# Last expert's down product split by columns into three stages, and the output stored in four pieces

### Which function is being tuned?

```python
def rms_norm(x, g):
    xf = x.astype(jnp.float32)
    y = xf * lax.rsqrt(jnp.mean(xf * xf, axis=-1, keepdims=True) + RMS_EPS)
    return (y * g.astype(jnp.float32)).astype(x.dtype)
...
    def expert_block(args):
        xb, e = args
        return (jax.nn.silu(xb @ w_gate[e]) * (xb @ w_up[e])) @ w_down[e]
...
    y = ybuf[dest] * sg[:, None].astype(x.dtype)
    out = jax.ops.segment_sum(y, stok, num_segments=n)
...
def reference(x, g_mix, ...):
    for l in range(DEPTH):
        h = rms_norm(x, g_mix[l])
        x = x + hybrid_mixer(h, ...)
        h = rms_norm(x, g_ffn[l])
        if l % 2 == 0:
            x = x + swiglu(h, ...)
        else:
            x = x + moe_swiglu(h, ...)
    return rms_norm(x, g_final)
```

### Which lines change?

The 1024 columns of the last expert's down product are divided into stages of 512, 256 and 256 columns (`STAGES`), each in a bank of its own. Units 16 to 21 of the last expert do all columns as before, with the second 512 written as two pieces of 256. Units 22 and 23 are both kept in the ring and walked stage by stage: stage 0 of both units, stage 1 of both, then the combination of stage 0, stage 2 of unit 22, the combination of stage 1, stage 2 of unit 23, and the combination of stage 2. ScalarE and VectorE round, add, and take squares of each stage as its data comes; the sums of squares go to six cells, which a reduction adds at the end. Unit 23 is rounded in one piece. The table for the root is loaded earlier, the gain is multiplied into the lower 512 columns ahead of the norm, and each engine finishes one half of the columns for both tiles of tokens. The output leaves in four pieces of 256 KB, two started by SyncE and two by ScalarE, where it left in two of 512 KB, both started by SyncE.

```diff
-LAST_PART = 7 * 256
+STAGES = ((0, 512), (512, 256), (768, 256))
 A_BANK = (6, 7, 6, 0, 1, 2)
 G_BANK = (3, 4, 5, 3)
 C_BANK = ((4, 5), (3, 6))
+LAST_A_BANK = (6, 7, 6, 0, 1, 5)
+Y_BANK = (6, 7, 2)
+STAGE_BANK = ((4, 5), (3, 0), (1, 6))
...
+def stage_pieces(uu, stage, quarters=11):
+
+    q0, out = quarters * uu, []
+    for q in range(q0, q0 + quarters):
+        if q % 4 in ((0, 1), (2,), (3,))[stage]:
+            if out and stage == 0 and q % 4 == 1 and out[-1][1] == q // 4:
+                out[-1] = out[-1][:4] + (512,)
+            else:
+                out.append(((q - q0) * 256, q // 4, (q % 4) // 2, (q % 2) * 256, 256))
+    return out
...
-            for t in range(T):
-                sp.wait_ge(f_out[t], 1)
-                sp.dma_start(out_t[:, t, :], xg_ffn[:, t, :]).then_inc(out_done, 16)
-            sp.wait_ge(out_done, 16 * T)
+            sp.wait_ge(f_low, 1)
+            sp.dma_start(out_t[:, 0, 0:512], xg_ffn[:, 0, 0:512]).then_inc(out_done, 16)
+            sp.wait_ge(f_high, 1)
+            sp.dma_start(out_t[:, 0, 512:], xg_ffn[:, 0, 512:]).then_inc(out_done, 16)
+            sp.wait_ge(out_done, 16 * 2 * T)
...
-                if first_part:
-                    nc.scalar.activation(whi[:, s, 0:first_part], slot[:, 0:first_part], ACT.Copy).then_inc(last_hi, 1)
-                nc.scalar.activation(whi[:, s, first_part:], slot[:, first_part:], ACT.Copy).then_inc(hi_ready, 1)
+                nc.scalar.activation(whi[:, s, :], slot, ACT.Copy).then_inc(hi_ready, 1)
...
+            def y_hi_stage(stage, done):
+
+                c0, wd = STAGES[stage]
+                nc.scalar.activation(y_hi[:, c0 // P:(c0 + wd) // P, :],
+                                     ps[:, Y_BANK[stage], 0:wd].rearrange("p (k n) -> p k n", n=P),
+                                     ACT.Copy).then_inc(done, 1)
+
+            def stage_squares(p, stage, t, added, count):
+
+                c0, wd = STAGES[stage]
+                act.wait_ge(added, count)
+                if p or stage or t:
+                    act.wait_ge(f_ss, 6 * p + 2 * stage + t)
+                c = 36 + 3 * t + stage
+                nc.scalar.activation(yb[:, c0:c0 + wd], xs[:, t, c0:c0 + wd], ACT.Square,
+                                     accum_out=small[:, c:c + 1]).then_inc(f_ss, 1)
+
+            def last_down(p):
+                act.wait_ge(stage_done, 2 * p + 1)
+                y_hi_stage(0, m_yhi)
+                nc.scalar.activation(small[:, 31:32], small[:, 30:31], ACT.Sqrt).then_inc(act_step, 1)
+                act.wait_ge(stage_done, 2 * p + 2)
+                y_hi_stage(1, sb_hi)
+                stage_squares(p, 0, 0, c_added, 4 * NE * (p + 1) - 3)
+                stage_squares(p, 0, 1, c_added, 4 * NE * (p + 1) - 2)
+                stage_squares(p, 1, 0, sb_added, 2 * p + 1)
+                act.wait_ge(unit_used, U_MOE + NE * U_EXPERT * (p + 1))
+                y_hi_stage(2, m_yhi)
+                stage_squares(p, 1, 1, sb_added, 2 * p + 2)
+                stage_squares(p, 2, 0, c_added, 4 * NE * (p + 1) - 1)
+                stage_squares(p, 2, 1, c_added, 4 * NE * (p + 1))
...
-            nc.scalar.activation(small[:, 31:32], small[:, 30:31], ACT.Sqrt).then_inc(act_step, 1)
+                act.wait_ge(f_ss, 12)
+
+            act.wait_ge(eps_ready, 1)
+            act.wait_ge(f_v, 1)
+            nc.scalar.activation(small[:, 20:22], small[:, 42:44], ACT.Sqrt, bias=small[:, 44:45],
+                                 scale=1.0 / D).then_inc(f_sd, 1)
+            act.wait_ge(f_r, 1)
+            act.wait_ge(f_xg, 2)
             for t in range(T):
-                act.wait_ge(c_added, 4 * NE - 2 + 2 * t)
-                if t:
-                    act.wait_ge(f_ss, t)
-                nc.scalar.activation(yb[:], xs[:, t, :], ACT.Square, accum_out=small[:, 16 + t:17 + t]).then_inc(f_ss, 1)
-            act.wait_ge(f_v, 1)
-            nc.scalar.activation(small[:, 20:22], small[:, 18:20], ACT.Sqrt).then_inc(f_sd, 1)
-            act.wait_ge(f_r, 1)
-            act.wait_ge(xg_ready, 4 * 4 + 1)
-            nc.scalar.activation(xg_ffn[:, 0, :], xg_ffn[:, 0, :], ACT.Copy, scale=small[:, 24:25]).then_inc(f_out[0], 1)
+                nc.scalar.activation(xg_ffn[:, t, 0:512], xg_ffn[:, t, 0:512], ACT.Copy,
+                                     scale=small[:, 24 + t:25 + t]).then_inc(f_low, 1)
+            act.wait_ge(f_low, 2)
+            act.dma_start(out_t[:, 1, 0:512], xg_ffn[:, 1, 0:512]).then_inc(out_done, 16)
+            act.wait_ge(f_high, 2)
+            act.dma_start(out_t[:, 1, 512:], xg_ffn[:, 1, 512:]).then_inc(out_done, 16)
...
-                    if last and i == U_EXPERT - 1:
-
-                        s, (_, slot, _) = (base + i) % RING, raw_slot(base + i)
-                        first = slice(0, LAST_PART)
-                        dve.wait_ge(last_hi, k0 // NE + 1)
-                        nc.vector.tensor_tensor(wlo[:, s, first], slot[:, first], whi[:, s, first].bitcast(f32),
-                                                ALU.subtract).then_inc(last_lo, 1)
-                        split(base + i, off, start=LAST_PART)
-                    elif not (last and i >= U_EXPERT):
+                    if not (last and i >= U_EXPERT):
                         split(base + i, off)
...
+            def y_lo_stage(stage, seen, count, done):
+
+                dve.wait_ge(seen, count)
+                c0, wd = STAGES[stage]
+                part = slice(c0 // P, (c0 + wd) // P)
+                nc.vector.tensor_tensor(y_lo[:, part, :],
+                                        ps[:, Y_BANK[stage], 0:wd].rearrange("p (k n) -> p k n", n=P),
+                                        y_hi[:, part, :].bitcast(f32), ALU.subtract).then_inc(done, 1)
+
+            def stage_add(stage, t, filled, count, added):
+
+                dve.wait_ge(filled, count)
+                c0, wd = STAGES[stage]
+                src = ps[:, STAGE_BANK[stage][t], 0:wd]
+                xpart = xs[:, t, c0:c0 + wd]
+                nc.vector.scalar_tensor_tensor(xpart, src, gate[:, t, NE - 1:NE], xpart,
+                                               ALU.mult, ALU.add).then_inc(added, 1)
+
+            def gained_low(t, added, count):
+
+                dve.wait_ge(added, count)
+                nc.vector.tensor_tensor(xg_ffn[:, t, 0:512], xs[:, t, 0:512], gain[:, 0:512], ALU.mult).then_inc(f_xg, 1)
+
+            def last_down(p):
+                c = 4 * NE * (p + 1)
+                y_lo_stage(0, m_yhi, 2 * NE * (p + 1) - 1, m_y)
+                y_lo_stage(1, sb_hi, p + 1, sb_lo)
+                stage_add(0, 0, c_filled, c - 3, c_added)
+                stage_add(0, 1, c_filled, c - 2, c_added)
+                dve.wait_ge(gainf_in, 16)
+                gained_low(0, c_added, c - 3)
+                stage_add(1, 0, sb_filled, 2 * p + 1, sb_added)
+                stage_add(1, 1, sb_filled, 2 * p + 2, sb_added)
+                y_lo_stage(2, m_yhi, 2 * NE * (p + 1), m_y)
+                stage_add(2, 0, c_filled, c - 1, c_added)
+                stage_add(2, 1, c_filled, c, c_added)
+                gained_low(1, c_added, c)
...
-            nc.vector.tensor_tensor(xg_ffn[:, 0, :], xs[:, 0, :], gain[:], ALU.mult).then_inc(xg_ready, 1)
-            dve.wait_ge(f_ss, 2)
-            nc.vector.tensor_scalar(small[:, 18:20], small[:, 16:18], 1.0 / D, 1e-6, ALU.mult, ALU.add).then_inc(f_v, 1)
+            dve.wait_ge(f_ss, 6)
+            sums = small[:, 36:42].rearrange("p (t j) -> p t j", t=T)
+            nc.vector.tensor_reduce(small[:, 42:44], sums, op=ALU.add, axis=AX.X).then_inc(f_v, 1)
+            dve.wait_ge(f_v, 1)
+            flink(nc.vector.tensor_scalar(small[:, 18:20], small[:, 42:44], 1.0 / D, 1e-6, ALU.mult, ALU.add))
             dve.wait_ge(f_sd, 1)
             inverse_root(small[:, 18:20], small[:, 20:22], small[:, 24:26], small[:, 26:28], flink, f_r)
             dve.wait_ge(f_r, 1)
-            nc.vector.scalar_tensor_tensor(xg_ffn[:, 1, :], xs[:, 1, :], small[:, 25:26], gain[:],
-                                           ALU.mult, ALU.mult).then_inc(f_out[1], 1)
+            for t in range(T):
+                nc.vector.scalar_tensor_tensor(xg_ffn[:, t, 512:], xs[:, t, 512:], small[:, 24 + t:25 + t], gain[:, 512:],
+                                               ALU.mult, ALU.mult).then_inc(f_high, 1)
...
-            def flat_unit(n, pieces, hi, lo, banks, tiles, is_first, is_last, off=0, passes=None):
+            def flat_unit(n, pieces, hi, lo, banks, tiles, is_first, is_last, off=0, own_third=False):
 
                 s = n % RING
-                if passes is None:
-                    pe.wait_ge(lo_ready, off + (n + 1))
-                else:
-                    pe.wait_ge(last_lo, passes)
+                pe.wait_ge(lo_ready, off + (n + 1))
                 for c in sorted({pc[1] for pc in pieces}):
                     row = [pc for pc in pieces if pc[1] == c]
```

(135 more changed lines are left out.)

### What does the profiler show before the change?

How to read it: one execution, slowest core, us unless ns; L and a number is a source line. 1 busy time by engine, 2 the same in 40 slices (tenths; PEclk the granted TensorE clock), 3 DMA queues, 4 the chain that set the end, 5 groups by cost and what they waited for, 6 DMA issues and landing times.

```text
span 1266.1 us, 17626 instructions
## 1 busy us (share of the span) xinstructions
PE 1239.3 (98%) x7233; PEld 1123.6 (89%) x7233; DVE 919.9 (73%) x614; ACT 792.7 (63%) x642; POOL 0.2 (0%) x4
## 2 busy tenths in 40 slices
PE   7999999999999999999999999999999999999996
PEld 7999999999999988888888888888888888888884
DVE  5555544545564578878878878878888888887885
ACT  5474534333556477667767767767767767776774
POOL 0000000000000000000000000000000000000000
PEclk9999999999999999999999999999999999999999
DMA  9654655554454659989999999999998999999991
GB/s 299 192 168 138 208 200 183 183 183 132 136 162 135 229 179 362 356 310 361 353 331 332 370 332 338 362 336 321 359 359 319 357 349 312 363 352 328 344 362 81
DMA packets 108879, 350.59 MB, mean 277 GB/s; under 512 B 6304, under 2 KB 66080, under 8 KB 100640
## 3 DMA queue, kind: packets, MB, share of 16 engines
q1 hardware_dynamic: 108832, 349.92, 77.4%
HBM read 348.85 MB, written 1.05 MB: 276 GB/s over the span
## 4 chain that ended last, share of the span: by engine, by line
PE 95%; DVE 2%; ACT 1%; issue 1%; DMA 0%; SPq 0%; DVEq 0%; ACTq 0%
PE ps L919 92%; PE ps L1227 2%; PE ps L1005 1%; DVE wlo L583 1%; DMA raw<-in_w_in_dram 0%; PE ps L1157 0%; ACT whi L335 0%; PE ps L1034 0%; ACT yb L362 0%; ACT pT L417 0%; PE ps L1066 0%; ACT z L398 0%; DVE xs L831 0%; ACT whi L342 0%; PE ps L1256 0%
## 5 line engine op out<-in xcount | busy, mean ns | idle before, releaser
L583 DVE TENSOR_TENSOR wlo<-raw,whi 128x2816 fp32r<-128x2816 f32 (+1 forms) x246 | 734.6, 2986 | 290.0 <-ACT whi L342 150.2
L335 ACT ACTIVATE whi<-raw 128x2816 fp32r<-128x2816 f32 x195 | 498.2, 2555 | 243.8 <-PE ps L919 243.8
L919 PE MATMUL ps<-whi,hThi 128*128 128x468 f32 (+2 forms) x1504 | 429.4, 341 | 3.5 <-ACT z L398 2.4
L919 PE MATMUL ps<-whi,hTlo 128*128 128x468 f32 (+2 forms) x1504 | 423.8, 337 | 0.0
L919 PE MATMUL ps<-wlo,hThi 128*128 128x468 f32 (+2 forms) x1504 | 423.8, 337 | 0.0
L919 PEld LDWEIGHTS ps<-whi,hThi 128*128 128x128 f32 x1504 | 283.5, 190 | 23.7 <-ACT z L398 2.6
L919 PEld LDWEIGHTS ps<-wlo,hThi 128*128 128x128 f32 x1504 | 285.6, 190 | 19.3
L919 PEld LDWEIGHTS ps<-whi,hTlo 128*128 128x128 f32 x1504 | 285.5, 190 | 19.2
L342 ACT ACTIVATE whi<-raw 128x2048 fp32r<-128x2048 f32 (+1 forms) x51 | 111.2, 2180 | 149.2 <-PE ps L919 140.7
L919 PE MATMUL ps<-whi,aThi 128*128 128x512 f32 (+1 forms) x560 | 171.6, 353 | 1.5 <-DVE aTlo L734 1.5
L919 PE MATMUL ps<-whi,aTlo 128*128 128x512 f32 (+1 forms) x560 | 168.6, 347 | 0.0
(11 more groups left out here) (143 smaller groups left out, 535.1 us busy)
## 6 DMA issues: line engine op xcount, KB each, us to landing
raw<-in_moe_w_gate_dram SPq DMA_DIRECT2D x64, 1408.0 KB, 8.1
raw<-in_moe_w_up_dram SPq DMA_DIRECT2D x64, 1408.0 KB, 8.3
raw<-in_moe_w_down_dram SPq DMA_DIRECT2D x64, 1408.0 KB, 8.3
raw<-in_w_in_dram SPq DMA_DIRECT2D x22, 1024.0 KB, 5.4
raw<-in_dense_w_gate_dram SPq DMA_DIRECT2D x8, 1408.0 KB, 6.0
raw<-in_dense_w_up_dram SPq DMA_DIRECT2D x8, 1408.0 KB, 6.0
raw<-in_dense_w_down_dram SPq DMA_DIRECT2D x8, 1408.0 KB, 6.4
raw<-in_w_out_dram SPq DMA_DIRECT2D x8, 1024.0 KB, 5.1
```

Source lines behind the costliest of these rows:

```text
L335: nc.scalar.activation(whi[:, s, first_part:], slot[:, first_part:], ACT.Copy).then_inc(hi_ready, 1)
L583: nc.vector.tensor_tensor(wlo[:, s, start:width], slot[:, start:width], whi[:, s, start:width].bitcast(f32), ALU.subtract).then_inc(lo_rea ...
L919: return nc.tensor.matmul(out_ap, lhsT, rhs, start=start, stop=stop)
```

### How long did it take before?

| | us |
|---|---|
| median of 3 runs | 1266.0 |
| lowest, highest | 1265.95, 1267.92 |
| the profiled execution: time, span | 1268.19, 1266.1 |
| granted TensorE clock, share of full speed | 0.997 |
| PE busy (share of span) | 1239.3 (98%) |
| DVE busy | 919.9 (73%) |
| ACT busy | 792.7 (63%) |
| PE line 919, share of the chain that ended last | 92% |

### Did it help?

New time over old: 1.0019, so close to no change.

| | before | after |
|---|---|---|
| median of 12 runs, us | 1266.64 | 1269.54 |
| lowest, highest, us | 1264.93, 1269.70 | 1266.55, 1271.56 |
| ratio after / before | | 1.0019, 95% interval 1.0010 to 1.0028 |
| profiled execution: time, span, us | 1268.19, 1266.1 | 1270.67, 1268.8 |
| granted clock | 0.997 | 0.992 |

The changed kernel is slower by 0.2%, some 2.4 us by the ratio.

What follows compares the result with a forecast made beforehand. The prediction took TensorE to bound the kernel until the last unit's product ends, then a chain of short steps. Savings there of 1.85 us, less 0.1 to 0.2 us for stores, went with a forecast of 1264.3 us, range 1263.0 to 1265.6.

Steps and rivals of the forecast that it cites:

- a tail some 1.7 us shorter: Last stretch, from unit 23's rounding on: savings summing to 1.85 us, less 0.1 to 0.2 us for the stores.
- A stall of 0.3 us for unit 23's data: TensorE finishes stage 0 of unit 22 at about 1246.3 us; unit 23's `wlo` is ready at about 1246.6 us.
- the last product 1.7 us later: On TensorE, stage 2 ends at about 1254.15 us, 1.7 us later than the product's end before.
- the last addition 0.6 us earlier: With 256 columns left after the products, the last addition ends at about 1256.7 us instead of 1257.30 us.
- The forecast wait of 0.4 us for ScalarE: After stage 2, the last 256 columns wait an estimated 0.4 us while ScalarE is busy with squares.
- The last expert's units ahead of unit 23, put at nothing: Ahead of the final stretch: the change acts on that stretch alone, and TensorE's order holds the same products.
- The 5 us that the prediction feared from them: 256-column pieces in units 16 to 23 or new waits delay TensorE some 5 us: 1269 us; chance of slower 0.05.
- Smaller product, smaller squares and the branch beside them, 0.7 us: Final norm: gain product halved from 1.23 us, squares quartered, branch alongside, added reduction 0.2 us; saves some 0.7 us.
- Final scaling halved, 0.55 us: Before the first store: the final scaling of 1.15 us is halved, saving 0.55 us.
- Stores, 0.1 to 0.2 us more: Output: same transfer time from the first start, plus 0.1 to 0.2 us for more starts and smaller transfers.

Runs made afterwards that it cites:

- before_dead12: The kernel before, with 12 small never-run memsets on VectorE at the head of the skipped branch body; measured 1269.77 us, ratio 1.0019.

### Why was the prediction wrong?

The prediction said 1264.3 us, no change beyond 0.2%, from a tail some 1.7 us shorter. The tail is the stretch from ScalarE's start on rounding unit 23, the last unit of weights, to the end. Measured were 1269.54 us against 1266.64 us, a ratio of 1.0019 (1.0010 to 1.0028): slower, and outside the range.

**The main cause is the taken branch that skips the second round of experts.** In the kernel before, VectorE went on 0.60 us after it; in the changed kernel it goes on after 3.05 us and ScalarE after 3.12 us, and both stand between the last addition to `xs` and the root of the final norm. The change did not touch the branch. It added code: by a count of the program's instructions VectorE's branch stands 6 later and jumps over 142 instead of 137 (ScalarE's 13 later, and over 178 instead of 163). By the transfers below, its target was then no longer among the code at hand. Three runs show that the place of the branch and its target in the code makes the loss:

- With twelve never-run instructions put into the skipped body of the kernel before, VectorE's gap became 2.91 us and the time 1.0019 (1.0006 to 1.0033) of before. ScalarE's gap stayed at 0.48 us there, so VectorE's alone is enough.
- With the changed kernel's branch moved 20 instructions on by waits that were long since fulfilled, and ScalarE's 60, the jumps as long as ever, VectorE's gap fell to 0.61 us and the ratio to 0.9999 (0.9989 to 1.0009).
- With the skipped body taken out of the changed kernel, VectorE's gap was 0.22 us and the ratio 0.9994 (0.9986 to 1.0003).

That the engine waits for code to be loaded is read from the transfers. In the kernel before one packet of 8192 bytes starts 1.1 us after ScalarE's branch (1253.21 us, the packet 1254.33 us) and one 1.2 us after VectorE's (1257.03 and 1258.21 us). In the changed kernel two such packets start at 1260.1 us, 1 us after the branches, and the engines go on at 1262.1 and 1262.3 us. In the kernel with the moved branch such packets start 0.4 to 0.6 us after the engines had gone on. What fills the 1.6 us between the packet's arrival and the engine's next record stays open.

The forecasts for before_dead12 and for the moved branch count in blocks of code. No run shows such a block; what the runs showed in its place is the price of each place: VectorE's jumps of 137, 149, 142 and, 20 instructions on, 142 again took 0.60, 2.91, 3.05 and 0.61 us to the next record.

Point by point:

- *A stall of 0.3 us for unit 23's data, the last product 1.7 us later, and the last addition 0.6 us earlier.* Right in the sum, in part by luck. Unit 23's `wlo`, what its rounding leaves over, was ready 5.7 us after its rounding began, as forecast, and TensorE waited about 0.35 us. The last addition ended 15.86 us after the start of the rounding where it was 16.39 us: 0.53 us saved. But ScalarE started on the last sum 2.05 us later than before, not 1.7 us: the products of 256 columns start 0.120 us apart where half of 512 columns takes 0.117 us, some 0.25 us in this stretch. The forecast wait of 0.4 us for ScalarE did not come, and this covered it.
- *The last expert's units ahead of unit 23, put at nothing.* Their narrower products and new waits cost 0.16 us. The 5 us that the prediction feared from them did not come.
- *Smaller product, smaller squares and the branch beside them, 0.7 us.* This step failed, twice. It let the branch run beside other work, as it did before: there the load of the expert count and the branch stood ahead of the waits for the additions, and VectorE's queue went through load and branch from 1256.12 to 1257.09 us, while the additions ran until 1257.30 us. In the changed code the product of the lower half waits for the last addition first, and the load and the branch stand behind that wait, so they became part of the chain. With both left out of a changed kernel without the skipped body, the stretch from the last addition to the root was 1.04 us; with both in, 1.43 us, and in the kernel before without that body it was also 1.41 us. With the body in and the target at hand it was 1.73 us in the kernel before and 1.82 us in the changed kernel with the moved branch. So even then the smaller product and squares save nothing. And with the target not at hand the stretch is 4.26 us instead of 1.73 us: 2.5 us more, not 0.7 us less. The 0.54 us of "issue" behind the branch stood in the chain of waits before; the prediction took the branch for a fixed cost and did not ask what it hangs on.
- *Final scaling halved, 0.55 us.* Nearly right: 0.44 us.
- *Stores, 0.1 to 0.2 us more.* Right: about 0.2 us in this pair of profiles, though the same four stores took 5.0 and 5.4 us in two other kernels. The pieces moved one queue after the other: ScalarE's queue issued its first store 0.6 us after SyncE's, but its data began to move 1.4 us later than SyncE's.
- *Left out:* 0.35 us saved between root and scaling, a gap of 0.53 us in the kernel before between two tiny steps of VectorE. It is gone in every other kernel whose profile was taken, the one with the twelve never-run instructions too, so it goes with where the code lies and not with the stages. A packet of code starts at 1260.8 us there, 1.2 us after the gap's start, as one does behind the branches; whether the two belong together no run tested.

The sum for the tail is -0.53 + 2.53 - 0.35 - 0.44 + 0.20 = +1.4 us in the profiles, and the 0.16 us ahead of it make 1.6 us. The measured ratio means 2.4 us (1.3 to 3.5), so the 1.6 us lie within it. The profiled execution of the changed kernel has another 1.1 us that were there by 470 us, far ahead of the last expert. The profiles of all kernels differ ahead of the tail by up to 4.3 us (the rounding of unit 23 starts between 1237.9 and 1242.2 us), of which 4.1 us are there by 470 us; whether that part differs between the kernels over many runs was not tested.

What the stages are worth by themselves is not clear of noise. With the skipped body taken out of both, the changed kernel's tail is 23.7 us against 24.4 us, and 0.16 us of these 0.7 us are lost again ahead of it. The ratios are 0.9994 and 0.9999 with overlapping intervals, and the medians 1266.37 and 1265.87 us, the other way.

### To carry to other kernels

A branch that is taken on a chain of waits was a cost here that went with the layout of the code: look at the "issue" behind it, which was between 0.54 and 2.99 us on VectorE as instructions were added before the branch or into the body that it skips. Put the load of the condition and the branch where the engine's queue can pass them while the engine still works, ahead of the last wait and not behind it: behind it they were worth 0.4 us here, with the target near (left out, not moved; no run moved them). When a change off the branch moves the time by a few microseconds either way, compare the gaps behind the branches in both traces before the new code is blamed.

### What was unexpected of the hardware?

- Twelve instructions that never run cost 0.19% of the time (0.06% to 0.33%), by a gap of 2.91 us instead of 0.60 us behind one branch.
- A branch had three prices: 0.22 to 0.32 us from the branch to the next record when it jumps over nothing, 0.48 to 0.68 us with the skipped body in place and the target at hand, and 2.9 to 3.1 us where, by the transfers, the target had to be loaded (VectorE and ScalarE). On TensorE, whose skipped body is over a thousand instructions long, it was 3.7 to 3.9 us, off the chain.
- In the changed kernel VectorE's packet of code arrives some 1.4 to 1.5 us after the branch, and the engine goes on only some 1.6 us after that.
- Stores issued by ScalarE began to move data 1.6 us after their issue, those of SyncE 0.9 us after theirs, in the changed kernel. It is no fixed cost of ScalarE's queue: with the branch moved it was 0.9 us there too, and both queues' data moved together.
